# First norm of a transformer block: VectorE's order of work, halves of the latent weights, early bias rows, and TensorE's latents ahead of the turn of the normed latents

### What is the reference?

```python
h = rmsnorm(x, attn_norm)                       # x: (16, 2048, 1024)
proj = jnp.einsum('bsd,dc->bsc', h, w_in)
dq, dk, dv, cq, ckv, kr, ga, gb = jnp.split(proj, IN_SPLIT_POINTS, axis=-1)
# cq: 384 columns, ckv: 256, kr: 32 (together the 672 columns of w_lat)
...
q  = einsum(rmsnorm(cq, q_norm), w_uq)          # 8 heads of 64 + 32
kv = einsum(rmsnorm(ckv, kv_norm), w_ukv)       # 8 heads of 64 + 64
k_rope = apply_rope(kr, 32, 10000.0)            # [x1*cos - x2*sin, x2*cos + x1*sin]
...
# chunk-causal differential attention and MLA, gates, w_out + residual,
# SwiGLU FFN + residual, gated per-layer embedding + residual, final RMSNorm
```

### What does the change do?

VectorE's loop gets a new order: the copy of `hT`, the norm of tile i+1, the copies of `latT` and `krT` of tile i-3, and then the rotary products and `ltm` of tile i-2. The three rotary multiplications become one over a broadcast operand, and GpSimd adds in two pieces (the signs of the sine in the table are swapped to match). On TensorE lat of tile i-1 goes ahead of lt of tile i-3 and vm of tile i-4. `w_lat` is loaded in two halves, each with a semaphore of its own. In the first sequence GpSimd issues the next weights between the steps of its loop, SyncE loads the constants after tiles 0 and 1 of x and holds the latents' gains and rotary table, and x from tile 3 on, until the first half of `w_lat` is in. VectorE's preparation of the bias rows moves to step 1 of its loop, and the lambda that waits for ScalarE behind stage `r`.

```diff
@@
         ltm = [at("ltm%d" % i, R0 + 123904 + 1536 * i, [128, 768], BF16) for i in range(2)]
         lgb = at("lgb", R0 + 119808, [128, 640], F32)
         tkr = at("tkr", R0 + 129536, [128, NT, 64], F32)
-        kra = [at("kra%d" % i, R0 + 133632 + 128 * i, [128, 32], F32) for i in range(2)]
-        krb = [at("krb%d" % i, R0 + 133888 + 128 * i, [128, 32], F32) for i in range(2)]
+        krx = [at("krx%d" % i, R0 + 133632 + 256 * i, [128, 2, 32], F32) for i in range(2)]
         junkA = at("junkA", R0 + 134144, [128, D], BF16)
         junkL = at("junkL", R0 + 136192, [128, 640], BF16)
         krT = at("krT", R0 + 165376, [128, SQ], BF16)
@@
+        d_wl0 = sem("d_wl0")
@@
                             ins = e.transpose(out=out[:, c * 128:(c + 1) * 128],
                                               in_=hnA[i % 2][:, c * 128:(c + 1) * 128], identity=ident[:])
                         ins.then_inc(full[b], 1)
+                    if 1 <= i < NT + 1:
+                        t = i - 1
+                        if t == 0:
+                            e.wait_ge(d_wl0, 16 * (s + 1))
+                        r = (P0, P1)[t % 2]
+                        use(("lat", s, t), r)
+                        wait_tile(("nA", s, t))
+                        ts_ = slice(t * 128, (t + 1) * 128)
+                        for c in range(8):
+                            if t == 0 and c == 4:
+                                wait_w(("lat", s))
+                            e.matmul(pair(r)[:, 0:512], lhsT=hT[:, c, ts_], rhs=wl[:, c, 0:512], start=c == 0, stop=c == 7)
+                            ins = e.matmul(pair(r)[:, 512:672], lhsT=hT[:, c, ts_], rhs=wl[:, c, 512:672], start=c == 0,
+                                           stop=c == 7)
+                        ins.then_inc(full[r], 1)
+                        w_last[("lat", s)] = B.at[("lat", s, t)][:2]
                     if 3 <= i < NT + 3:
                         t = i - 3
                         use(("lt", s, t), 4)
@@
                         use(("vm", s, t), 5)
                         wait_tile(("lt", s, t))
                         group(bk(5), [(latT[:, 3 + c, t * 128:(t + 1) * 128], wv[:, c, :]) for c in range(2)], full[5])
-                    if 1 <= i < NT + 1:
-                        t = i - 1
-                        if t == 0:
-                            wait_w(("lat", s))
-                        r = (P0, P1)[t % 2]
-                        use(("lat", s, t), r)
-                        wait_tile(("nA", s, t))
-                        ts_ = slice(t * 128, (t + 1) * 128)
-                        for c in range(8):
-                            e.matmul(pair(r)[:, 0:512], lhsT=hT[:, c, ts_], rhs=wl[:, c, 0:512], start=c == 0, stop=c == 7)
-                            ins = e.matmul(pair(r)[:, 512:672], lhsT=hT[:, c, ts_], rhs=wl[:, c, 512:672], start=c == 0,
-                                           stop=c == 7)
-                        ins.then_inc(full[r], 1)
-                        w_last[("lat", s)] = B.at[("lat", s, t)][:2]
 
             def pe_r(s):
                 wr, wq, wk = parts(("r0", s), (3, 256), (8, 256), (8, 256))
@@
                 for i in range(NT + 3):
                     t = i - 2
                     n = s * NT + t
+                    if s == 0 and i == 1:
+                        dve_setup()
+                    if i < NT and i % 2:
+                        b = filled(("nA", s, i))
+                        e.tensor_copy(out=hT[:, :, i * 128:(i + 1) * 128],
+                                      in_=bk(b).bitcast(BF16).rearrange("p (c t) -> p c t", c=8)).then_inc(back[b], 1)
+                    if i + 1 < NT:
+                        normed(s, "A", i + 1)
+                    if 0 <= i - 3 < NT:
+                        u = slice((i - 3) * 128, (i - 2) * 128)
+                        b = filled(("lt", s, i - 3))
+                        src = bk(b).bitcast(BF16).rearrange("p (c t) -> p c t", c=8)
+                        e.tensor_copy(out=latT[:, 0:5, u], in_=src[:, 0:5, :])
+                        e.tensor_copy(out=krT[64:96, u], in_=src[64:96, 5, :]).then_inc(back[b], 1)
                     if 0 <= t < NT:
                         if t == 0:
                             e.wait_ge(d_lgb, 48 * (s + 1))
@@
                             e.wait_ge(l_kr, n - 1)
                         r = B.at[("lat", s, t)][0]
                         lp = pair(r)
-                        e.tensor_tensor(out=kra[t % 2][:], in0=lp[:, 640:672], in1=tkr[:, t, 0:32], op=ALU.mult)
-                        e.tensor_tensor(out=krb[t % 2][:, 0:16], in0=lp[:, 656:672], in1=tkr[:, t, 32:48], op=ALU.mult)
-                        e.tensor_tensor(out=krb[t % 2][:, 16:32], in0=lp[:, 640:656], in1=tkr[:, t, 48:64],
-                                        op=ALU.mult).then_inc(l_ab, 1)
-                    if i < NT and i % 2:
-                        b = filled(("nA", s, i))
-                        e.tensor_copy(out=hT[:, :, i * 128:(i + 1) * 128],
-                                      in_=bk(b).bitcast(BF16).rearrange("p (c t) -> p c t", c=8)).then_inc(back[b], 1)
-                    if 0 <= i - 3 < NT:
-                        u = slice((i - 3) * 128, (i - 2) * 128)
-                        b = filled(("lt", s, i - 3))
-                        src = bk(b).bitcast(BF16).rearrange("p (c t) -> p c t", c=8)
-                        e.tensor_copy(out=latT[:, 0:5, u], in_=src[:, 0:5, :])
-                        e.tensor_copy(out=krT[64:96, u], in_=src[64:96, 5, :]).then_inc(back[b], 1)
-                    if i + 1 < NT:
-                        normed(s, "A", i + 1)
-                    if 0 <= t < NT:
+                        e.tensor_tensor(out=krx[t % 2][:], in0=lp[:, 640:672].unsqueeze(1).broadcast_to([128, 2, 32]),
+                                        in1=tkr[:, t, :].rearrange("p (m c) -> p m c", m=2), op=ALU.mult).then_inc(l_ab, 1)
                         c = 4 * (n % 4)
                         e.wait_ge(l_rs, n + 1)
                         e.scalar_tensor_tensor(out=ltm[t % 2][:, 0:384], in0=lp[:, 0:384], scalar=lst[:, c + 2:c + 3],
@@
                 e.tensor_tensor(out=lprod[:, 0, :], in0=lamt[:, 0, :], in1=lamt[:, 1, :], op=ALU.mult)
                 chain(e.tensor_tensor(out=lprod[:, 1, :], in0=lamt[:, 2, :], in1=lamt[:, 3, :], op=ALU.mult))
                 e.tensor_reduce(out=lsm[:, 0:2], in_=lprod[:], axis=AX.X, op=ALU.add).then_inc(c_lam, 1)
+
+            def dve_lambda():
                 e.wait_ge(as_, 1)
                 chain(e.tensor_tensor(out=lsm[:, 4:5], in0=lsm[:, 3:4], in1=lsm[:, 2:3], op=ALU.subtract))
                 chain(e.tensor_scalar(out=lsm[:, 5:6], in0=lsm[:, 4:5], scalar1=-LAM_INIT, scalar2=None, op0=ALU.add))
 
             for s in range(nseq):
                 dve_al(s)
+                dve_r(s)
                 if s == 0:
-                    dve_setup()
-                dve_r(s)
+                    dve_lambda()
                 dve_mla(s)
                 dve_diff(s)
                 dve_c(s)
@@
                         e.tensor_tensor(out=lst[:, c + 2:c + 4], in0=lst[:, 16 + c:18 + c],
                                         in1=mhalf[:].broadcast_to([128, 2]), op=ALU.pow).then_inc(l_rs, 1)
                         e.wait_ge(l_ab, n + 1)
-                        e.tensor_tensor(out=ltm[t % 2][:, 640:672], in0=kra[t % 2][:], in1=krb[t % 2][:],
+                        k = krx[t % 2]
+                        e.tensor_tensor(out=ltm[t % 2][:, 640:656], in0=k[:, 0, 0:16], in1=k[:, 1, 16:32], op=ALU.add)
+                        e.tensor_tensor(out=ltm[t % 2][:, 656:672], in0=k[:, 0, 16:32], in1=k[:, 1, 0:16],
                                         op=ALU.add).then_inc(l_kr, 1)
                     if i + 2 < NT:
                         of_x(s, i + 2)
+                    if s == 0 and i < 3:
+                        wqn, wkn, wv = w_mla(s)
+                        out, src = ((wv, w_v_d), (wkn, w_kn_d), (wqn, w_uqn_d))[i]
+                        e.dma_start(out=out, in_=wview(src)).then_inc(wfull[1], 16)
+                    if s == 0 and 6 <= i < 9:
+                        wr, wrq, wrk = parts(("r0", s), (3, 256), (8, 256), (8, 256))
+                        out, src = ((wr, wview(w_uqr_d)), (wrq, wview(w_qc_d)[:, :, 0:256]),
+                                    (wrk, wview(w_kc_d)[:, :, 0:256]))[i - 6]
+                        e.dma_start(out=out, in_=src).then_inc(wfull[2], 16)
 
             def gone(key):
                 b, _, n = B.at[key]
@@
             def cols(a, n):
                 return w_in_v[:, :, a:a + n]
 
+            def load_lat(s):
+                (wl,) = parts(("lat", s), (8, 672))
+                if s:
+                    b, n = w_last[loads[("lat", s)][2]]
+                    e.wait_ge(full[b], n)
+                e.dma_start(out=wl[:, 0:4], in_=wview(w_lat_d)[:, 0:4]).then_inc(d_wl0, 16)
+                load(("lat", s), (wl[:, 4:8], wview(w_lat_d)[:, 4:8]))
+
```

(25 more changed lines are left out.)

### Where does the old version spend its time?

One profiled execution on the slowest core, in us unless ns is written; L12 is line 12 of the kernel. 1 busy time (PEld: TensorE's weight loads), 2 busy tenths in 40 slices (PEclk: granted clock), 3 DMA queues, 4 the chain that ended last, 5 costly groups with the idle time before them and its releaser, 6 DMA issues.

```text
span 2883.0 us, 65781 instructions; the slowest of 8 cores (2867.0 to 2883.0 us)
## 1 busy us (share of the span) xinstructions
PE 2747.3 (95%) x23920; PEld 1641.8 (57%) x23920; DVE 1343.1 (47%) x3282; ACT 1243.1 (43%) x1705; POOL 591.1 (21%) x1074
## 2 busy tenths in 40 slices
PE   4899999999999999999978999999999999999998
PEld 3445568874444458448444555788744444674573
DVE  4755447773335221222777553577733542112237
ACT  3345589992223110220452665899822231002124
POOL 3520012221102110111356000222311121002113
PEclk9999999999999999999999999999999999999999
DMA  8333422215436674686663425322253466747852
GB/s 183 86 80 79 83 45 53 53 38 64 39 65 124 89 98 63 90 99 92 163 162 85 99 63 80 52 53 52 38 67 41 88 110 86 98 59 92 108 87 117
DMA packets 350700, 239.79 MB, mean 83 GB/s; under 512 B 153650, under 2 KB 323762, under 8 KB 350388
## 3 DMA queue, kind: packets, MB, share of 16 engines
q0 software_dynamic: 230240, 113.00, 31.6%
q1 hardware_dynamic: 120148, 122.58, 16.1%
HBM read 290.84 MB, written 33.55 MB: 113 GB/s over the span
## 4 chain that ended last, share of the span: by engine, by line
PE 86%; DVE 4%; DMA 3%; issue 3%; ACT 3%; POOL 1%; SPq 0%; DVEq 0%; ACTq 0%; POOLq 0%
PE ps L514 60%; PE ps L749 9%; PE ps L719 6%; PE ps L671 4%; PE ps L693 2%; PE ps L647 2%; ACT pt L979 2%; PE ps L579 1%; DMA wslot<-w_ukv_v 1%; PE ps L558 1%; DMA h2T<-hnG 1%; DVE hnA L1099 1%; DVE rtmp L1166 1%; PE ps L502 1%; DMA odT<-odn 1%
## 5 line engine op out<-in xcount | busy, mean ns | idle before, releaser
L514 PE MATMUL ps<-h2T,wslot 128*128 128x512 bf16 x2816 | 610.1, 379 | 0.1
L986 ACT ACTIVATE pt<-ps 128x1024 bf16<-128x1024 f32 x544 | 504.6, 1134 | 10.3 <-PE ps L719 7.3
L514 PEld LDWEIGHTS ps<-h2T,wslot 128*128 128x128 bf16 x2816 | 275.0, 98 | 329.2 <-issue 0.2
L514 PE MATMUL ps<-hT,wslot 128*128 128x512 bf16 x1792 | 413.3, 379 | 0.0
L1026 ACT ACTIVATE sg<-ps 128x512 f32<-128x512 f32 x176 | 105.1, 597 | 634.9 <-PE ps L514 634.9
L979 ACT ACTIVATE pt<-ps 128x1024 bf16<-128x1024 f32 (+1 forms) x320 | 271.2, 894 | 181.8 <-PE ps L671 144.0
L749 PE MATMUL ps<-V,pt 128*128 128x129 bf16 x4352 | 315.4, 221 | 9.0 <-DVE odf L1244 4.6
L1341 DVE TENSOR_TENSOR hid<-ps,sg 128x512 bf16<-128x512 f32 x176 | 121.5, 691 | 417.0 <-PE ps L514 417.0
L514 PE MATMUL ps<-wslot,hid 128*128 128x256 bf16 x2816 | 308.1, 273 | 0.0
L514 PEld LDWEIGHTS ps<-wslot,hid 128*128 128x128 bf16 x2816 | 275.5, 98 | 32.7
L514 PEld LDWEIGHTS ps<-hT,wslot 128*128 128x128 bf16 x1792 | 168.8, 98 | 189.0 <-issue 1.1
(11 more groups left out here) (154 smaller groups left out, 3379.6 us busy)
## 6 DMA issues: line engine op xcount, KB each, us to landing
wslot<-w_ffn_gate POOLq DMA_DIRECT2D x44, 512.0 KB, 6.9
wslot<-w_ffn_up POOLq DMA_DIRECT2D x44, 512.0 KB, 9.4
wslot<-w_ffn_down POOLq DMA_DIRECT2D x16, 1408.0 KB, 13.1
xsA<-x SPq DMA_DIRECT2D x32, 512.0 KB, 9.9
xsD<-x SPq DMA_DIRECT2D x32, 512.0 KB, 3.8
y<-ys SPq DMA_DIRECT2D x32, 512.0 KB, 2.7
scr<-stg SPq DMA_DIRECT2D x24, 512.0 KB, 2.9
rtab<-rope_tabs SPq DMA_DIRECT2D x32, 256.0 KB, 3.7
```

Of the source, the lines that this page charges most:

```text
L514: ins = e.matmul(out, lhsT=lh, rhs=rh, start=i == 0, stop=i == n - 1)
L986: e.activation(out=p[:], in_=pair(r), func=AF.Exp, scale=SC_D).then_inc(back[r], 1)
```

### How fast was the old version?

| what | value |
| --- | --- |
| times of 3 runs | 2880.7, 3156.55 and 2897.19 us, median 2897.19 |
| the profiled execution | 2884.55 us |
| its span on the slowest core | 2883.0 us (8 cores: 2867.0 to 2883.0) |
| mean granted clock of TensorE, by core | 0.988 to 0.994 |
| busy share of the span | TensorE 95%, VectorE 47%, ScalarE 43%, GpSimd 21% |
| stage `al` and its end, first sequence | about 10 to 117 us of the span |
| stage `al`, second sequence | about 1455 to 1540 us of the span |
| 60 to 70 us | TensorE busy 8.75 us, VectorE 8.45 us, granted clock 1.00, 181 GB/s |
| 1490 to 1500 us | TensorE busy 8.69 us, VectorE 8.44 us, granted clock 1.00, 107 GB/s |

### What was predicted before the run?

TensorE was taken to set the kernel's pace, waiting in the changed stage. First sequence: 11 + 5 us gained less 9; second: about 9 lost less 1 or 2; sum near zero, so 2884 us, range 2858 to 2904 us.

### Faster or slower?

The kernel now needs 0.6% more time.

The changed kernel is slower by a little: the ratio of its time to that of before is 1.006, with a 95% interval of 1.0046 to 1.0074, some 17 us. The medians of 22 runs each are 2905.14 and 2884.89 us. Both sets hold executions in which the cores of one die ran at a lower granted clock; the ratio leaves them out, and without them the changed kernel's median is 2899.1 us.

The account below looks back on a forecast made before the run.

Parts of the forecast that it names:

- ring of 5.0 us a tile: Steady tiles of the changed stage: latents, turn, VectorE's copies, rotary product, `ltm` and hand-over form a loop of 5.0 us.
- `ltm` "now" stands behind the copy of `latT`: VectorE's loop: `ltm` of tile i-2 newly waits behind tile i-3's copy, closing the loop of 5.0 us a tile.
- The 4.4 us for a tile before: Steady tiles of the kernel before: about 4.4 us on average, read from the rows of 63.76 to 68.1 us.
- 11 us for the early first latents: Start of the first sequence: halved weights and x held back end the first tile's latents about 11 us earlier.
- 5 us for the early bias rows: First sequence: preparing the bias rows early removes TensorE's 4.8 us wait for them, counted as 5 us.
- 9 us for the ring: Each sequence: the loop costs 0.6 us more for each of 16 tiles, about 9 us.
- 7 to 8 us longer: Second sequence: about 9 us lost to the loop, less 1 or 2 us for earlier norms at its start.
- The prediction's strongest rival: Changed stage: longer waits bring half the clock over 32 tiles, some 93 us, 2977 us; slower by over 2%: chance 0.03.

### Why was the prediction right and wrong?

The main cause of the measured slowdown is a ring between TensorE and VectorE, which TensorE's new order closes. VectorE's `ltm` (the normed latents of a tile) stands behind the copy of the turned latents of the tile before (`latT`), that copy waits for a turn which TensorE now does behind the next tile's latents, and the latents after those wait for `ltm` to free their PSUM pair. The ring sets 5.03 us for a tile where the kernel before took 4.36 us on average: 7.4 us over 11 steady tiles of the first sequence, and 8.3 us between the first and the last latents of the second, together 15.7 of the 18.6 us that the two sequences lost up to their first scores. With TensorE's old order put back, all else as changed, a tile took 3.97 us and the ratio to before was 0.9995; with TensorE's new order kept and VectorE's two copies moved behind `ltm`, 4.12 us and 0.9989; with both new orders but none of the new loads, the same 5.03 us; with TensorE's new order alone in the kernel before, 6.2 to 7.9 us and 1.0226.

- **The forecast of a ring of 5.0 us a tile was right.** It runs through the latents, the turn, VectorE's copies and `ltm`. Its terms were put at 2.3, 0.6, 0.76, 0.1, 1.05 and 0.25 us and measured 2.28, 0.60, 0.76, 0.14, 1.01 and 0.24 us. The Trainium skill, "TensorE: Matmul & The Clock Gate", section "Wait — 56ns, not 53.3ns?", gives the start-to-start time of a matmul as its columns over 2.4 GHz plus about 2.5 ns at the full clock; for eight pairs of 512 and 160 columns an estimate from that is 2.28 us, and the trace agrees.
- **What closes it was named only in part.** The prediction said that `ltm` "now" stands behind the copy of `latT`. It stood there before as well, with the norm of the next tile between them. The new place of the turn on TensorE closes the ring, and VectorE's new order shortens it by taking the norm (1.28 us) out: 6.22 us for the shortest tiles without it, 5.03 us with it. The 4.4 us for a tile before were read from 63.76 to 68.1 us, which is no whole tile (the next latents start at 68.54 us); the number holds because tiles of 4.78 and 3.94 us take turns.
- **The first sequence is where the prediction failed.** It took 11 us for the early first latents and 5 us for the early bias rows as gained, less 9 us for the ring: 7 us ahead. It came out 7.2 us behind at the first scores (the start of the attention), 14 us worse than forecast.
- **The failed step: that the first tile's latents end 11 us earlier and that this lead lasts.** The first latents did start 12.2 us earlier (18.4 against 30.6 us), but they ended only 7.6 us earlier (27.4 against 35.0 us), as they then waited for the second half of `w_lat`, and the latents of tile 4 started at 51.2 against 51.0 us. The term was worth nothing. Before, x had come early and `w_lat` was the last thing to arrive; in the changed kernel tiles 2 and 3 of x come late instead. ScalarE's squares of these tiles, core 3, before:

```profile
14.41 1.06 ACT L927 ACTIVATE junkA<-xsA 128x1024 bf16<-128x1024 f32 x1 [0.69 <-DMA xsA<-x]
...
17.53 1.06 ACT L927 ACTIVATE junkA<-xsA 128x1024 bf16<-128x1024 f32 x1 [1.98 <-DMA xsA<-x]
```

  and in the changed kernel, where the squares of the first latents stand behind those of tile 3:

```profile
26.03 1.06 ACT L929 ACTIVATE junkA<-xsA 128x1024 bf16<-128x1024 f32 x1 [12.25 <-DMA xsA<-x]
...
33.28 1.06 ACT L929 ACTIVATE junkA<-xsA 128x1024 bf16<-128x1024 f32 x1 [6.10 <-DMA xsA<-x]
34.24 0.19 ACT L929 ACTIVATION_READ_ACCUMULATOR junkA<-xsA 128x1 f32 x1
34.34 0.47 ACT L945 ACTIVATE junkL<-ps 128x384 bf16<-128x384 f32 x1
```

  With SyncE's transfers no longer held back until the first half of `w_lat` is in, tile 4 still started at 50.6 us, so the hold is not it. With both new orders but the old loads and constants it started at 48.0 us: the new loads cost 3.2 us there instead of bringing 11. Which of them makes x late was not isolated. The Trainium skill, "Perfetto Trace Analysis", section "DMA Optimizations", says that splitting a transfer may let some work start sooner; the first latents did start sooner, and the trace shows no gain at tile 4.
- **The second failed step: that the early bias rows remove their 4.8 us.** They removed the wait and uncovered another. VectorE's first product of stage r (the projections behind the tiles) needs a rotary table whose load starts only with the last tile; with the bias work moved back behind the tiles, VectorE began stage r 9.6 us after its last copy, with the bias work early 9.1 us. TensorE began the stage 4.0 us earlier, and 0.8 us of that were left at the first scores.
- **The second sequence was forecast 7 to 8 us longer and came out 11.4 us longer.** The ring costs 0.67 us a tile and not 0.6, which would be 10.1 us over 15 tiles. From the first to the last latents the sequence took 75.9 us where it took 67.6, 8.3 us more, so a gain of 1 to 2 us at the start is there (on core 3 the third tile's latents start 3.31 us after the second's, where the ring takes 5.03). What the forecast left out is the end: from the last latents to stage r it takes 8.8 us where it took 6.7, and the way to the first scores is 0.7 us longer.
- **Half the clock did not come in the steady stretches, but it came at the start.** The prediction's strongest rival was that the longer waits bring half the clock through the whole stage. In the steady stretches the granted clock stayed at 1.00 on core 3, with TensorE busy 7.24 us of 10 at 1490 to 1500 us. In the first sequence, however, TensorE stood 2.60 us for the late tile 3 of x and then ran at half clock. Core 3, changed kernel and then the kernel before:

```profile
39.00:43.00 4.00, 3.73 (x13) 1.85 (x14) 1.80 (x3) 0.41 (x2) 2.52 (x4) 0.50 1.03 268
```

```profile
40.00:43.00 3.00, 2.98 (x28) 1.75 (x25) 2.89 (x6) 0.38 (x1) 2.51 (x4) 1.00 1.10 283
```

  The granted clock, the third number from the end, was 0.50 (1.2 GHz) against 1.00 (2.4 GHz). The latents of tile 2 took 4.6 us where they took 2.5, and those of tile 3 followed after 7.22 us where the ring takes 5.03: by that difference an estimated 2.2 us of the lead went here. All eight cores show a lowered clock between 35 and 45 us, and latents of tile 2 of 3.8 to 4.6 us. In the kernel before, four cores paid a like price one tile later (3.7 to 4.7 us for the latents of tile 3); core 3 is not one of them. With TensorE's new order alone in the kernel before, where TensorE waited 2.4 us in a tile, the rival did come true in part: every second or third tile ran its latents at a granted clock near 0.5 and took 7.6 to 7.9 us on core 3.
- **The time.** 2884 us and no change were forecast; the median is 2905.14 us, just above the range up to 2904 us, and the ratio of 1.006 is clear of no change.

### What carries over to other kernels?

When two in-order engines hand buffers to each other, lay out one period of both queues and follow every wait around until it returns to where it began; the longest such ring is the least time of a tile, whatever the busy shares say. Check which orders were there already: here moving one step on TensorE closed the ring over an order that VectorE had before. VectorE busy 6.81 us of 10 and TensorE busy 7.24 us of 10, with 1.38 us of waiting in each 5.03 us tile, is how it looks. Judge an early start by the end of the first tile and by a steady tile behind it. Count a wait at the start as gained only up to the next arrival that the same transfers feed, and look behind a wait that you remove for the load that was hidden under it.

### What was not expected?

- In the changed kernel's first 10 to 20 us the transfers moved 120 GB/s at a busy share of 0.82, where before they moved 252 GB/s; from 30 to 40 us they moved 295 GB/s against 155.
- The cores of the kernel before differ in this stage: the last matmul of its latents starts at 97.4 to 104.7 us. They part at tile 4 already (48.1 to 55.2 us), and the four that start it late are the four with slow latents of tile 3. In the changed kernel all cores lie between 106.3 and 109.1 us; the ring sets them all.
- With TensorE's new order alone, tiles of 6.22 us are mixed with tiles of 7.6 to 7.9 us in both sequences. The longer ones ran their latents at a granted clock near 0.5 (0.52 from 1516 to 1519 us and 0.50 from 1530 to 1533 us on core 3). On all eight cores each tile of more than 7 us had latents of 3.5 us or more, against 2.4 us at the full clock. TensorE waited 2.4 us in a tile there; with the 1.38 us of the changed kernel its steady tiles kept the full clock.
